# The start of a two-block transformer kernel, regrouped by pairs of modulation chunks

### What is the reference?

```python
def rms_norm(x, g):
    xf = x.astype(jnp.float32)
    y = xf * lax.rsqrt(jnp.mean(xf * xf, axis=-1, keepdims=True) + NORM_EPS)
    return (y * g.astype(jnp.float32)).astype(x.dtype)

def modulate(h, shift, scale):
    return h * (1 + scale) + shift
...
def neighborhood_attention(q, k, v, kc, vc, rpb):
...
```

### Which lines change?

The 8 chunks are loaded in pairs, a chunk of the shift and the chunk of the scale for the same two feature tiles, and the first projection weights are loaded ahead of them; the value weights and the next q and k weights are loaded within the prologue too. Pairs of squares are added on VectorE and summed over partitions by four accumulated matmuls. VectorE multiplies a tile by the inverse root alone, ScalarE applies scale and shift as soon as the pair of that tile is there (latent and context tokens in two instructions) and rounds all 768 tokens in one, and VectorE makes the low part. TensorE projects q and k, for latent and for context tokens, in the prologue tile by tile into four banks: tiles 0 and 1 after the second pair, then the rows and columns of pairs 2 and 3, then tiles 2 to 7. Three `keep_busy` matmuls are added. The attention stage begins with the values, between which the sums for the norm of q and k lie.

```diff
...
@@ -593,37 +554,53 @@
 def prologue(nc, m):
...
+        ring = sb("ada_first", [P, 4, CHUNK])
+        unit = sb("h_unit", [P, KT, TOK])
...
+        chunks = [c for j in range(PAIR) for c in (j, PAIR + j)]
+        place = {c: n for n, c in enumerate(chunks)}
...
+                def load_ada(c):
+                    n = place[c]
+                    if n >= 4:
+                        sp.wait_ge(E.sem, E.at(f"ada{chunks[n - 4]}"))
+                    sp.dma_start(ring[:, n % 4, :], m.stream[c]).then_inc(landed[n % 4], 16)
+
                 sp.dma_start(m.vec[:, :], m.in_vec).then_inc(vec_in, 16)
                 sp.dma_start(m.cst[:, :], m.in_cst[:, 0:CST["swap"][1]]).then_inc(m.small_in, 16)
                 sp.dma_start(m.h[:, 0:KT // 2, :], m.in_h[:, 0:KT // 2, :]).then_inc(h_in, 16)
                 sp.dma_start(m.h[:, KT // 2:KT, :], m.in_h[:, KT // 2:KT, :]).then_inc(rest_in, 16)
-                for c in range(FIRST):
-                    if c == 4:
-                        sp.dma_start(m.raw[:, 0, :], m.stream[N_ADA]).then_inc(m.first_in, 16)
-                    if c >= 4:
-                        sp.wait_ge(E.sem, E.at(f"ada{c - 4}"))
-                    sp.dma_start(slots[c % 4], m.stream[c]).then_inc(landed[c % 4], 16)
+                sp.dma_start(m.raw[:, 0, :], m.stream[N_ADA]).then_inc(m.first_in, 16)
+                for j in range(PAIR):
+                    load_ada(j)
+                    load_ada(PAIR + j)
+                for p in range(2):
+                    sp.dma_start(m.raw[:, 1, p * KT * P:(p + 1) * KT * P],
+                                 m.stream[N_ADA + 3 * p + 1, :, 0:KT * P]).then_inc(m.second_in, 16)
+                sp.wait_ge(m.G.sem, m.G.at("w0_lo"))
+                sp.dma_start(m.raw[:, 0, :], m.stream[N_ADA + 3]).then_inc(m.first_in, 16)
@@ -633,40 +610,125 @@
                 act.activation(sig[:, :], col(m, "cc"), ACT.Exp, scale=-1.0).then_inc(*A.mark("exp_c"))
                 act.wait_ge(h_in, 16)
                 act.wait_ge(D.sem, D.at("eps"))
-                norm.act(act, rest_in)
-                act.wait_ge(E.sem, E.at("lamdot"))
-                act.activation(lam[:, :], m.bank[:, 5, 0:2], ACT.Exp).then_inc(*A.mark("exp_lam"))
+                for k in range(KT):
+                    if k == KT // 2:
+                        act.wait_ge(rest_in, 16)
+                    act.activation(unit[:, k, :], m.h[:, k, :], ACT.Square).then_inc(*A.mark(f"sq{k}"))
                 act.wait_ge(m.first_in, 16)
                 act.activation(m.wh[:, 0, :], m.raw[:, 0, :], ACT.Copy).then_inc(*A.mark("w0_hi"))
+                act.wait_ge(E.sem, E.at("summed"))
+                act.activation(m.rstd[:, :], m.lin[0][:, 0:TOK], ACT.Ln, bias=m.misc[:, 0:1],
+                               scale=1.0 / DM).then_inc(*A.mark("ln"))
+                own(act, A)
+                act.activation(m.rstd[:, :], m.rstd[:, :], ACT.Exp, scale=-0.5).then_inc(*A.mark("root"))
+                act.wait_ge(E.sem, E.at("lamdot"))
+                act.activation(lam[:, :], m.bank[:, 6, 0:2], ACT.Exp).then_inc(*A.mark("exp_lam"))
+                for k in range(KT):
+                    if k == 6:
+                        act.wait_ge(m.second_in, 32)
+                        act.activation(m.wh[:, 1, :], m.raw[:, 1, :], ACT.Copy).then_inc(*A.mark("v0_hi"))
+                    act.wait_ge(*units.at(k + 1))
+                    act.wait_ge(D.sem, D.at(f"gsc{k // 2}"))
+                    for a, b, w in spans(TOK):
+                        x = unit[:, k, a:b]
+                        ins = act.activation(x, x, ACT.Identity, bias=m.mod[:, 0, 0, k, w:w + 1],
+                                             scale=m.gsc[:, 0, 0, k, w:w + 1])
+                    ins.then_inc(scaled.sem)
+                    act.wait_ge(*scaled.at(k + 1))
+                    act.activation(m.uh[:, k, :], unit[:, k, :], ACT.Copy).then_inc(high.sem)
 
             @block.tensor
             def _(pe):
                 pe.sem_inc(E.sem, CREDIT)
 
                 def rows(c):
-                    pe.wait_ge(landed[c % 4], 16 * (c // 4) + 16)
-                    pe.wait_ge(D.sem, D.at(f"row{c - 2}") if c >= 2 else D.at("silu"))
-                    mod_rows(pe, m, m.bank[:, 2 + c % 2, :], slots[c % 4]).then_inc(*E.mark(f"ada{c}"))
-
-                def columns(c):
-                    pe.wait_ge(D.sem, D.at(f"row{c}"))
-                    return mod_columns(pe, m, pmod[:, 4 * c:4 * c + 4], part[:, c % 2, :])
+                    n = place[c]
+                    pe.wait_ge(landed[n % 4], 16 * (n // 4) + 16)
+                    pe.wait_ge(D.sem, D.at(f"row{chunks[n - 2]}") if n >= 2 else D.at("silu"))
+                    mod_rows(pe, m, m.bank[:, 2 + n % 2, :], ring[:, n % 4, :]).then_inc(*E.mark(f"ada{c}"))
+
+                def columns(j):
+                    if j >= 2:
+                        pe.wait_ge(D.sem, D.at(f"mod{j - 1}"))
+                    if j == 1:
+                        pe.wait_ge(A.sem, A.at("ln"))
+                    for x, c in enumerate((j, PAIR + j)):
+                        pe.wait_ge(D.sem, D.at(f"row{c}"))
+                        ins = mod_columns(pe, m, columns_out(j)[:, 4 * x:4 * x + 4], part[:, place[c] % 2, :])
+                    ins.then_inc(*E.mark(f"columns{j}"))
+
+                def project(k):
+                    wh, wl = (w[:, 0, :].rearrange("p (k n) -> p k n", k=KT) for w in (m.wh, m.wl))
+                    pe.wait_ge(*low_done.at(k + 1))
+                    for p in range(2):
+                        c = slice(p * P, p * P + P)
+                        mm3(pe, m.bank[:, 4 + p, :], wh[:, k, c], wl[:, k, c], m.uh[:, k, 0:LAT], m.ul[:, k, 0:LAT],
+                            k == 0, k == KT - 1)
+                    for p in range(2):
+                        c = slice(p * P, p * P + P)
+                        mm3(pe, m.bank[:, 6 + p, 0:CTX], wh[:, k, c], wl[:, k, c], m.uh[:, k, LAT:TOK],
+                            m.ul[:, k, LAT:TOK], k == 0, k == KT - 1)
+
                 pe.wait_ge(m.small_in, 16)
+                for n in range(KT // 2):
+                    pe.wait_ge(*paired.at(n + 1))
+                    for a, b, _ in spans(TOK):
+                        ins = pe.matmul(m.lin[0][:, a:b], cst(m, "ones"), unit[:, 2 * n, a:b], start=(n == 0),
+                                        stop=(n == KT // 2 - 1))
+                ins.then_inc(*E.mark("summed"))
                 pe.wait_ge(D.sem, D.at("sel"))
+                pe.matmul(m.bank[:, 6, 0:2], cst(m, "ones"), m.misc[:, 2:4], start=True,
+                          stop=True).then_inc(*E.mark("lamdot"))
                 rows(0)
+                keep_busy(pe, m, m.bank[:, 5, :], 1)
+                rows(4)
+                columns(0)
                 rows(1)
-                norm.pe(pe)
-                pe.matmul(m.bank[:, 5, 0:2], cst(m, "ones"), m.misc[:, 2:4], start=True,
-                          stop=True).then_inc(*E.mark("lamdot"))
-                columns(0)
-                for c in range(2, FIRST):
-                    rows(c)
-                    columns(c - 1)
-                columns(FIRST - 1).then_inc(*E.mark("columns"))
+                keep_busy(pe, m, m.bank[:, 5, :], 2)
+                rows(5)
+                columns(1)
+                pe.wait_ge(A.sem, A.at("exp_lam"))
+                pe.wait_ge(m.G.sem, m.G.at("w0_lo"))
+                project(0)
+                project(1)
+                rows(2)
+                rows(6)
+                columns(2)
+                rows(3)
+                rows(7)
+                columns(3)
+                for k in range(2, KT):
+                    project(k)
 
             @block.vector
             def _(dve):
                 dve.sem_inc(D.sem, CREDIT)
+
+                def row(c):
+                    n = place[c]
+                    dve.wait_ge(E.sem, E.at(f"ada{c}"))
+                    if n >= 2:
+                        dve.wait_ge(E.sem, E.at(f"columns{n // 2 - 1}"))
+                    dve.tensor_copy(part[:, n % 2, :], m.bank[:, 2 + n % 2, 0:2 * P]).then_inc(*D.mark(f"row{c}"))
+
+                def modulation(j):
+                    dve.wait_ge(E.sem, E.at(f"columns{j}"))
+                    mod_add(dve, m, columns_out(j)[:, 0:4], j)
+                    mod_add(dve, m, columns_out(j)[:, 4:8], PAIR + j).then_inc(*D.mark(f"mod{j}"))
+                    own(dve, D)
+                    mod_gain(dve, m, PAIR + j).then_inc(*D.mark(f"gsc{j}"))
+
+                def low(k):
+                    dve.wait_ge(*high.at(k + 1))
+                    dve.tensor_tensor(m.ul[:, k, :], unit[:, k, :], m.uh[:, k, :].bitcast(F32),
+                                      ALU.subtract).then_inc(low_done.sem)
+
+                def by_root(k):
+                    dve.tensor_tensor(columns_as_rows(unit[:, k, 0:LAT]), grid(m.h[:, k, 0:LAT]), grid(m.rstd[:, 0:LAT]),
+                                      ALU.mult)
```

(167 more changed lines are left out.)

### Where does the old version spend its time?

One profiled execution on the slowest core, in us unless ns is written; L12 is line 12 of the kernel. 1 busy time (PEld: TensorE's weight loads), 2 busy tenths in 40 slices (PEclk: granted clock), 3 DMA queues, 4 the chain that ended last, 5 costly groups with the idle time before them and its releaser, 6 DMA issues. The chain is left out here.

```text
span 2699.7 us, 38258 instructions
## 1 busy us (share of the span) xinstructions
PE 2607.9 (97%) x14748; PEld 2126.0 (79%) x14748; DVE 1560.3 (58%) x2902; ACT 1068.8 (40%) x1860; POOL 877.5 (33%) x651
## 2 busy tenths in 40 slices
PE   6899999999999999999999999999999999999997
PEld 4787887788888888766678888778768888788886
DVE  4434355687787878567754444544456545516555
ACT  4454545422122223566542222454444444542222
POOL 1211121243333333111134444333334344445443
PEclk8999999999999999999999999999999999999999
DMA  6323333233333332100022223222212222222221
GB/s 247 118 78 100 110 113 102 86 118 109 109 109 109 104 104 67 65 32 32 32 79 93 93 95 102 87 67 74 79 47 87 79 78 79 87 96 85 94 94 63
DMA packets 69652, 243.02 MB, mean 90 GB/s; under 512 B 11780, under 2 KB 29700, under 8 KB 49288
## 3 DMA queue, kind: packets, MB, share of 16 engines
q1 hardware_dynamic: 69512, 241.15, 26.5%
HBM read 239.02 MB, written 2.10 MB: 89 GB/s over the span
## 5 line engine op out<-in xcount | busy, mean ns | idle before, releaser
L248 POOL TENSOR_TENSOR w_lo<-w_raw,w_hi 128x512 fp32r<-128x512 f32 x612 | 822.4, 1376 | 1712.7 <-ACT w_hi L241 595.1
L287 PE MATMUL bank<-u_hi,w_hi 128*128 128x512 f32 (+1 forms) x1952 | 737.0, 378 | 10.7 <-DVE u_lo L547 5.0
L289 PE MATMUL bank<-u_hi,w_lo 128*128 128x512 f32 (+1 forms) x1952 | 720.0, 369 | 0.0
L288 PE MATMUL bank<-u_lo,w_hi 128*128 128x512 f32 (+1 forms) x1952 | 719.6, 369 | 0.0
L287 PEld LDWEIGHTS bank<-u_hi,w_hi 128*128 128x128 f32 x1952 | 369.5, 189 | 83.1 <-issue 16.0
L288 PEld LDWEIGHTS bank<-u_lo,w_hi 128*128 128x128 f32 x1952 | 369.6, 189 | 64.6 <-issue 5.1
L289 PEld LDWEIGHTS bank<-u_hi,w_lo 128*128 128x128 f32 x1952 | 369.1, 189 | 62.6
L1052 DVE SCALAR_TENSOR_TENSOR resid<-bank,mod,resid 128x512 f32<-128x512 f32 (+1 forms) x384 | 242.0, 657 | 140.8 <-PE bank L289 136.4
L287 PE MATMUL bank<-hid_hi,w_hi 128*128 128x512 f32 (+1 forms) x768 | 275.5, 359 | 0.0
L289 PE MATMUL bank<-hid_hi,w_lo 128*128 128x512 f32 (+1 forms) x768 | 273.0, 355 | 0.0
L288 PE MATMUL bank<-hid_lo,w_hi 128*128 128x512 f32 (+1 forms) x768 | 272.1, 354 | 0.0
(11 more groups left out here) (417 smaller groups left out, 3889.4 us busy)
## 6 DMA issues: line engine op xcount, KB each, us to landing
w_raw<-stream SPq DMA_DIRECT2D x150, 1024.0 KB, 4.9
w_raw<-stream SPq DMA_DIRECT2D x56, 512.0 KB, 4.5
ada_ring<-stream SPq DMA_DIRECT2D x48, 512.0 KB, 4.7
bias<-bias SPq DMA_DIRECT2D x192, 64.0 KB, 2.3
ada_more<-stream SPq DMA_DIRECT2D x6, 1024.0 KB, 12.7
resid<-h SPq DMA_DIRECT2D x2, 1536.0 KB, 9.3
w_raw<-stream SPq DMA_DIRECT2D x8, 256.0 KB, 4.0
out<-resid SPq DMA_DIRECT2D x8, 256.0 KB, 2.0
```

The lines of the kernel that those rows point to most:

```text
L248: ins = eng.tensor_tensor(m.wl[:, s, w], m.raw[:, s, w], m.wh[:, s, w].bitcast(F32), ALU.subtract)
L287: pe.matmul(out, lh, rh, start=start, stop=False)
L288: pe.matmul(out, lh, rl, start=False, stop=False)
L289: return pe.matmul(out, ll, rh, start=False, stop=stop)
```

### How long did it take before?

| what | before |
|---|---|
| median of three (lowest to highest) | 2702.14 us (2701.58 to 2703.55) |
| the profiled execution | 2701.51 us, span 2699.7 us |
| TensorE busy | 2607.9 us, 97% of the span |
| VectorE, ScalarE, GpSimd busy | 1560.3, 1068.8, 877.5 us |
| mean granted TensorE clock | 0.991 of full speed |
| moved by the data queues | 243.02 MB, mean 90 GB/s |

### Did it help?

Faster: a run takes 0.5% less time than it did.

| what | before | after |
|---|---|---|
| median of five (lowest to highest) | 2701.81 us (2700.87 to 2703.55) | 2687.96 us (2687.21 to 2689.36) |
| ratio, 95% interval | | 0.995 (0.9937 to 0.9963) |
| span of the profiled execution | 2699.7 us | 2686.2 us |
| first projection matmul starts | 43.71 us | 29.89 us |
| first value matmul starts | 69.80 us | 53.70 us |

What follows compares the result with a forecast made beforehand. Where the change acts, latency was taken to bound the kernel: projections waited for all eight chunks. Scores starting near 79 us instead of about 87.4, all behind shifting alike, gave about 8 us gained: 2694.5 us, range 2689 to 2700.

Steps and rivals of the forecast that it cites:

- the path from the inverse root to the scores: Prologue into attention stage: root near 22 us, projections end near 57, scores start near 79 instead of about 87.4 us.
- VectorE's chain of products, low parts and copies: Behind the inverse root: about 27 us of VectorE work and perhaps 4 us of waits, last low part near 53 us.
- the end of the projections: Prologue on TensorE: after the last low part near 53 us a few matmuls queue, so projections end near 57 us.
- the inverse root of the norm: Prologue, start of the new chain: ready at about 22 us, by estimate.
- values, sums and change of block: Between projections and scores: change of block, values 17.3 us and sums about 3.3 us, so scores start near 79 us.
- The value weights left the path: Start of the values: the change takes the value weights, for whose GpSimd low part values waited 1.79 us, off the path.
- A tile's matmuls: Projections on TensorE: one tile's six matmuls of 512 and six of 256 columns take about 2.2 us at full clock.
- What lies behind shifted with it: Everything behind the start of the scores shifts alike: about 8 us gained.
- The prediction's other side: TensorE sinks to 1.2 GHz during pairs 2 and 3, into tiles 2 to 7; about 2704 us; slower given 0.06.

### Why was the prediction wrong?

The forecast was 2694.5 us in a range of 2689 to 2700; the kernel took 2687.96 us. Direction and cause were right, but the gain was nearly twice the one forecast (13.85 us against about 8): the path behind the early start was taken for a longer one than it is.

**The main cause.** TensorE's first projections no longer wait until shift and scale of all eight feature tiles are there. They start with the first pair of tiles, at 29.89 us instead of 43.71, and from there to 53.20 us TensorE is busy 22.95 of 23.34 us; at 53.40 q and k are projected, and the scores start at 73.7 us instead of 87.3. With the loads, sums and order behind the prologue left as the change has them, but no tile scaled until all eight shifts and scales were there, and so all rows and columns ahead of the projections, the kernel took 2697.94 us: 10.0 of the 13.85 us are gone. ScalarE then sets the pace, a tile every 2.08 us from 42.1 us on. Within this, the place of tiles 0 and 1 ahead of the last two pairs of modulation chunks is worth about 3.0 us by the medians: with VectorE's order suited to it and two filler matmuls, the kernel that does all pairs before tile 0 took 2690.97 us (five times, 2690.03 to 2692.80, all above those of the changed kernel). The two tiles fill a time in which chunks still land: in that kernel TensorE had to wait for the last chunk until 36.9 us. It also needs the next weights to be ready: with the value weights split only in the attention stage, TensorE waited 7.2 us for GpSimd and the kernel took 2696.69 us. The losses don't add up (10.0 and 8.7 exceed the gain), probably since a wait that one part leaves hides the other.

**The step that failed** is the path from the inverse root to the scores. The prediction let VectorE's chain of products, low parts and copies set the end of the projections, and made it too long: the inverse root of the norm at 22 us, 27 us of work, 4 us of waits, so the last low part (what rounding leaves of a tile, and TensorE needs) at 53 us, the end of the projections at 57 and the scores at 79. Measured were 50.2, 53.4 and 73.7 us, and TensorE's own work set the end. From its first projection at 29.89 us to the end of the last it took 23.5 us, 17.2 for eight tiles and 6.3 for the rows and columns of the last two pairs, and idled 0.4 us. The low parts of tiles 2 to 7 lay ready 0.8 to 6.1 us before TensorE took them. For tile 7, low part and first matmul:

```profile
48.94 1.29 DVE L723 TENSOR_TENSOR u_lo<-h_unit,u_hi 128x768 fp32r<-128x768 f32 x1 [0.69 <-ACT u_hi L638]
...
51.14 0.40 PE L287 MATMUL bank<-u_hi,w_hi 128*128 128x512 f32 x1
```

The 5.3 us between 79 and 73.7 split in three:

- 2.8 us up to the last low part. The root was ready 0.6 us sooner than estimated. From there VectorE was busy 23.6 us, not 27, and waited 5.2, not 4. The durations of its 48 instructions do add up to 27.3 us, but the next instruction starts before the last has ended: a product takes 1.21 and 0.43 us, 1.64 in all, and the next one follows after 1.37 us (30.99 to 32.36). Durations were added where the spacing of starts counts.
- 0.8 us behind it: 3.2 us from the last low part to the end of the projections, not 4. Tile 7's low part was ready at 50.23 us, TensorE took it at 51.14 and was done 2.3 us later.
- 1.7 us for values, sums and change of block: 20.3 us from the last projection to the scores, not 22. The change of block was 0.3 us of TensorE's time, where the sum left 1.4 for it; values and sums took 20.0 us, not 20.6.

**What was right.** The value weights left the path (the wait of 1.79 us became 0.30). A tile's matmuls took 2.1 us against 2.2 predicted. What lies behind shifted with it, though not quite alike: 13.6 us at the scores, 11.7 at the first down projection of the MLP, 13.5 at the end of the span. Where the 2 us went and came back is open.

**The rival that didn't come.** The prediction's other side was TensorE sinking to the 1.2 GHz level while it is fed in bursts. The granted clock was 1.00 in each stretch of 5 us from 20 to 50 us. Nor was the clock the gain: the kernel before, held at full clock by nine filler matmuls, took 2700.24 us, a ratio of 0.9998 (0.9989 to 1.0007), since VectorE sent a tile only every 1.7 us. The three filler matmuls of the change are worth nothing that can be told: without them 2688.60 us. The low level does come when TensorE has to wait: with all pairs before tile 0 and VectorE's order left as it was, TensorE idled 3.16 us, the granted clock was 0.50 from 35 to 40 us, and the kernel took 2694.78 us, 3.8 us more than with a suited order and two fillers; how much of that is the clock and how much the order was not separated. That idle gaps between bursts bring the low level back is what the Trainium skill says (TensorE: Matmul & The Clock Gate, "HAM oscillation"), and the trace of that kernel agrees, 0.50 behind the wait of 3.16 us.

### What carries over to other kernels?

When a stage needs a result for all tiles before the first consumer may start, hand it over by the smallest group that can be finished alone, and give the consumer the work of that group while the next one lands; check that the weights of the following stage are ready, or the gain turns into a wait there. The order in the queue of the engine between (here VectorE's copies) has to match the consumer's order: one and the same TensorE order lost 6.8 us of the gain with one VectorE order and 3.0 us with another and two fillers. When several engines hand tiles on, first ask whose work sets the end: here inputs lay ready 0.8 to 6.1 us before TensorE took them. When a chain is summed for an engine that runs instructions back to back, take the spacing of starts, not the durations.

### What did the runs show of the hardware?

VectorE and GpSimd slowed each other here. The low part of a tile (128x768, both inputs in SBUF) took 0.95 to 0.96 us, but 1.39 and 1.29 us while GpSimd made the low part of the value weights, whose four instructions took 6.53 us; four of the same size took 5.01 later, with VectorE idle for most of that time. After:

```profile
44.84 6.53 POOL L248 TENSOR_TENSOR w_lo<-w_raw,w_hi 128x512 fp32r<-128x512 f32 x4 [22.57 <-ACT w_hi L629]
...
46.87 1.39 DVE L723 TENSOR_TENSOR u_lo<-h_unit,u_hi 128x768 fp32r<-128x768 f32 x1 [1.67 <-ACT u_hi L638]
48.94 1.29 DVE L723 TENSOR_TENSOR u_lo<-h_unit,u_hi 128x768 fp32r<-128x768 f32 x1 [0.69 <-ACT u_hi L638]
...
58.58 5.01 POOL L248 TENSOR_TENSOR w_lo<-w_raw,w_hi 128x512 fp32r<-128x512 f32 x4 [7.21 <-ACT w_hi L1706]
```

With the value weights split in the attention stage, GpSimd idle here, all eight low parts took 0.944 to 0.959 us:

```profile
L720 DVE TENSOR_TENSOR u_lo<-h_unit,u_hi x8: 944/952/959, 29.1 to 48.6; 128x768 fp32r<-128x768 f32 x8
```

It does not look like a sharing of bandwidth, which would hardly hold up a single column: with all pairs before tile 0 and served first by VectorE, a subtraction of one column took 1.06 us beside GpSimd's work; with GpSimd idle it took 0.15 us. Beside it:

```profile
46.38 1.06 DVE L782 TENSOR_TENSOR misc<-lam 128x1 f32<-128x1 f32 x1
```

The same subtraction with the value weights split in the stage:

```profile
45.16 0.15 DVE L779 TENSOR_TENSOR misc<-lam 128x1 f32<-128x1 f32 x1
```

The Trainium skill (SBUF — State Buffer, "Who interferes with whom") says that a VectorE instruction with two inputs in SBUF contends with a GpSimd instruction that reads SBUF, and that this contention is an exclusive lock; the 1.06 us for one column agree with that. In the changed kernel it lay off the path, since TensorE took tile 7 0.9 us after its low part was ready.
